# Modulation tiles of a four-layer network gathered in the first feed-forward, and identity turns behind six mean squares

## The edit

The plan of which step takes which half tile of the modulation is rewritten. Before, layer 0's feed-forward took 32 half tiles, one a step; layer 2's first projections (`m_in`) took two, and layer 1's feed-forward 14, in two parts each. Now layer 0's feed-forward takes all 48, up to two a step, and the other two places none. They go round three accumulators in place of one, the columns of a block are summed a step later there, and the gains of even and odd layers have places of their own. Layer 2's feed-forward keeps its tiles. `stay_awake` adds 20 to 30 turns of the identity on TensorE, into a bank that nothing reads then, behind six of the mean squares.

```diff
+    two, one = blocks(0, 10, 12) + blocks(1, 0, 4) + blocks(2, 0, 10), blocks(1, 4, 12)
+    shared = [key for g in range(8) for key in two[4 * g:4 * g + 2] + one[2 * g:2 * g + 2] + two[4 * g + 2:4 * g + 4]]
...
-            phase("m_in", tiles=(1,) + (2,) * 4 + (4,), halves=(0,), mods=blocks(2, 9, 10), at=(3, 4), **base)
+            phase("m_in", tiles=(1,) + (2,) * 4 + (4,), halves=(0,), **base)
...
-        spread = layer == 1
-        in_ff1, at1, in_ff2, at2 = {
-            0: (blocks(0, 10, 12) + blocks(1, 0, 6), range(16), blocks(1, 6, 12) + blocks(2, 0, 2), range(16)),
-            1: (blocks(2, 2, 5) + [(2, 5, 0)], range(1, 15, 2), [(2, 5, 1)] + blocks(2, 6, 9), range(0, 14, 2)),
-            2: (blocks(2, 10, 12) + blocks(3, 0, 6), range(16), blocks(3, 6, 12), range(12)),
-            3: ((), (), (), ())}[layer]
-        phase("ff1", tiles=(2,) * 16, mods=in_ff1, at=at1, spread=spread, **base)
-        phase("to_h", tiles=((0,) * 7 + (4,)) * 2, splits=16, mods=in_ff2, at=at2, spread=spread, src="ff", gate=5, name="ff2", **base)
+        in_ff1, in_ff2, per1, per2 = {
+            0: (shared[:24], shared[24:], [1, 2, 2, 1] * 4, [1, 2, 2, 1] * 3 + [2, 2, 1, 1]),
+            2: (blocks(2, 10, 12) + blocks(3, 0, 6), blocks(3, 6, 12), 1, [1] * 12 + [0] * 4)}.get(layer, ((), (), 1, 1))
+        lag = range(16) if layer == 0 else ()
+        phase("ff1", tiles=(2,) * 16, mods=in_ff1, per=per1, lag=lag, **base)
+        phase("to_h", tiles=((0,) * 7 + (4,)) * 2, splits=16, mods=in_ff2, per=per2, lag=lag[:15], src="ff", gate=5, name="ff2", **base)
...
-        acc = bias
+        ff_acc = (bias, work[:, 4, :].rearrange("p (v n) -> p v n", v=2), work[:, 5, :].rearrange("p (v n) -> p v n", v=2))
...
+            def stay_awake(n):
+
+                for _ in range(n):
+                    nc.tensor.transpose(PS[:, 7, 0:P], ident[:, :], ident[:, :])
...
+                        elif not ph["final"]:
+                            stay_awake(30 if ph["squares"] == "joined" else w // 128 * 2 + 16)
...
+            behind = []
+
             def steps_of(ph):
+                lag = ph["layer"] == 0 and (ph["kind"] == "ff1" or ph.get("src") == "ff")
                 for i, st in enumerate(ph["steps"]):
                     if split_before_mods(ph, st):
                         split_w(st["s"] + 1)
-                    for key, ks in st["parts"] if not st["late"] else ():
-                        last = [None, None] if ks[0] == 0 else last
-                        mod_tile(key, st, last, ks)
+                    for key in st["mods"][:1] if not st["late"] else ():
+                        mod_tile(key, [None, None])
                     split_w(st["s"] + 1)
+                    if behind:
+                        mod_columns(behind.pop())
+                    for key in st["mods"][1:]:
+                        mod_tile(key, [None, None])
                     yield i, st, st["u"]
-                    if not st["late"]:
+                    if lag and i < 15:
+                        behind.append(st)
+                    elif not st["late"]:
                         mod_columns(st)
```

More of the change, by code:

```diff
@@ L58, in make_plan @@
     bank_of, nth = [], []
-    n = dict(s=0, u=0, x=0, norm=0, nrm=0, sq=0, sq7=0, head=0, mu=0, turn=0)
+    n = dict(s=0, u=0, x=0, norm=0, nrm=0, sq=0, sq7=0, head=0, mu=0, turn=0, carried=[])
     used = [0] * 4
@@ L70, in add_units, with phase @@
             n["u"] += 1
-    def phase(kind, tiles=(), units=0, mods=(), per=1, at=None, splits=0, extra=None, banks=(0, 1, 2, 3), halves=(), spread=False, **kw):
+    def phase(kind, tiles=(), units=0, mods=(), per=1, at=None, splits=0, extra=None, banks=(0, 1, 2, 3), halves=(), lag=(), **kw):
         ph = dict(kind=kind, norm=n["norm"], head=n["head"], x=n["x"], s=n["s"], u=n["u"], mu=n["mu"], **kw)
         mods = list(mods)
-        steps, rest = [], None
+        steps = []
+        count = (lambda i: per[i]) if isinstance(per, list) else (lambda i: per if at is None or i in at else 0)
         for i, e in enumerate(tiles):
-            st = dict(i=i, s=n["s"] if e is not None else None, u=n["u"], units=e or 0, mods=[], modu=None, modkey=None, parts=[], late=False,
+            st = dict(i=i, s=n["s"] if e is not None else None, u=n["u"], units=e or 0, mods=[], modu=None, modkey=None, late=False,
                       half=i in halves, extra=(extra or {}).get(i, ()))
@@ L80, in phase @@
             add_units((e or 0) + len(st["extra"]), banks)
[L81 to L87, removed]
+            st["mods"], mods = mods[:count(i)], mods[count(i):]
+            full = [key for key in st["mods"] if key[2]]
+            if i in lag:
+                full, n["carried"] = n["carried"], full
+            assert i in lag or not n["carried"]
             if full:
@@ L91, in phase @@
             steps.append(st)
-        assert not mods and rest is None
+        assert not mods
         add_units(units, banks)
@@ L166, in make_plan @@
             n["norm"] += 1
-    return phases, bank_of, nth
+    return phases, bank_of, nth, shared
 def build(nc, io):
-    plan, bank_of, nth = make_plan()
+    plan, bank_of, nth, shared = make_plan()
     ctx = ExitStack()
@@ L210, in build @@
         mod = sb("mod", [P, 2, 48, 2])
-        gain = sb("gain", [P, 2, KC, 2])
+        gain = sb("gain", [P, 2, 2, KC, 2])
         sink = sb("sink", [P, 16])
@@ L491, in build @@
                 after = None if st["s"] is None else split_raw.get(st["s"] + 1)
[L492 to L497, removed]
+                for t in ([after] if split_before_mods(ph, st) else []) + [mod_raw[key] for key in st["mods"][:1]] + [
+                        after] + [mod_raw[key] for key in st["mods"][1:]]:
+                    give_back(t)
         slot_of, follows, holder = [], [], [None] * SLOTS
@@ L614, in build, with acc_of @@
         mod_unit_of = {st["modkey"][:2]: st["modu"] for ph in plan for st in ph["steps"] if st["modkey"]}
-        mod_before = {}
-        before = None
+        def acc_of(key):
+            if key[:2] == (0, 3):
+                return second_acc
+            return ff_acc[shared.index(key) // 2 % 3 if key in shared else 0]
+        mod_before, users = {}, []
         for ph in plan:
@@ L619, in build @@
                 for key in st["mods"]:
[L620 to L623, removed]
+                    if key[2] == 0 and key not in by_pe and key[:2] != (0, 3):
+                        same = [other for other in users if acc_of(other) is acc_of(key)]
+                        if same:
+                            mod_before[key] = mod_unit_of[same[-1][:2]]
+                        users.append(key)
         late_step = next(st for ph in plan for st in ph["steps"] if st["late"])
-        def acc_of(key):
-            return second_acc if key[:2] == (0, 3) else acc
         def mod_vectors(key):
@@ L1595, in _ @@
                             nc.scalar.activation(Bc[:, :, :], Bc[:, :, :], ACT.Exp, scale=-1.0).then_inc(s_gr, 1)
-                            act.wait_ge(s_mcsum, ph["steps"][4]["modu"] + 1)
+                            act.wait_ge(s_mcsum, ph["mu"])
                             act.wait_ge(s_dec, 16)
@@ L1783, in split_half, with mod_tile @@
                                 w_h[:, n % 2, c].bitcast(F32), ALU.subtract).then_inc(s_wl, 1)
-            def mod_tile(key, st, last, ks=range(4)):
+            def mod_tile(key, last, ks=range(4)):
                 layer, b, half = key
@@ L1834, in mod_columns @@
                     step(ins)
-                    out = gain[:, which, :, 0:nv]
+                    out = gain[:, layer % 2, which, :, 0:nv]
                     step(V.tensor_scalar(out, m[:, 24 * which + 8:24 * which + 16, 0:nv], 1.0, None, ALU.add))
@@ L1904, in scaled @@
                     ins = V.scalar_tensor_tensor(out=nrm[:, j % 2, c], in0=h[:, k, c],
-                                                 scalar=gain[:, ph["which"], k, s:s + 1],
+                                                 scalar=gain[:, ph["layer"] % 2, ph["which"], k, s:s + 1],
                                                  in1=rs[:, c], op0=ALU.mult, op1=ALU.mult)
@@ L1978, in _ @@
                     for key in b1["mods"]:
-                        mod_tile(key, b1, [None, None])
-                    mod_tile(b3["mods"][0], b3, [None, None])
+                        mod_tile(key, [None, None])
+                    mod_tile(b3["mods"][0], [None, None])
                     mod_columns(b1)
-                    mod_tile(b3["mods"][1], b3, [None, None])
+                    mod_tile(b3["mods"][1], [None, None])
                     mod_columns(b0)
@@ L1994, in _ @@
                         dve.wait_ge(s_mcol, mod_unit_of[2, 3] + 1)
-                        step(V.tensor_tensor(gain[:, 0, :, 0], gain[:, 0, :, 0], vec[:, V_FIN:V_FIN + KC], ALU.mult))
+                        step(V.tensor_tensor(gain[:, 0, 0, :, 0], gain[:, 0, 0, :, 0], vec[:, V_FIN:V_FIN + KC], ALU.mult))
```

(3 more changed lines are left out.)

## What the kernel has to compute

```python
mod = silu_c @ w_mod[l] + b_mod[l]              # (1024) @ (1024, 6144), every layer
mod_c = silu_cc @ w_mod[l] + b_mod[l]           # the same for the context
sh1, sc1, g1, sh2, sc2, g2 = jnp.split(mod[:, None, :], 6, axis=-1)
...
a = modulate(rms_norm(h, norm1_g[l]), sh1, sc1)
...                                             # the mixer: attention, mLSTM, ...
h = h + g1 * mix
h = h + g2 * sq_relu_mlp(modulate(rms_norm(h, norm2_g[l]), sh2, sc2), w_ff1[l], w_ff2[l])

def sq_relu_mlp(h, w1, w2):                     # 1024 -> 4096 -> 1024
    return jnp.square(jax.nn.relu(h @ w1)) @ w2
```

## Baseline

| what | value |
|---|---|
| median of three runs | 2269.53 us (2269.21 to 2269.83) |
| profiled execution, its own time | 2270.17 us |
| its span | 2268.4 us |
| granted TensorE clock, mean of the span | 0.982 |
| TensorE busy | 2165.1 us (95%) |
| VectorE busy | 1642.1 us (72%) |
| ScalarE busy | 886.1 us (39%) |
| GpSimd busy | 716.1 us (32%) |
| one split (line 1774), mean of the kernel | 1436 ns |
| granted clock, 438 to 446 us and 446 to 470 us (layer 0's second norm) | 0.81 and 0.92 |

### Its profile

One profiled execution on the slowest core, in us unless ns is written; L12 is line 12 of the kernel. 1 busy time (PEld: TensorE's weight loads), 2 busy tenths in 40 slices (PEclk: granted clock), 3 DMA queues, 4 the chain that ended last, 5 costly groups with the idle time before them and its releaser, 6 DMA issues.

```text
span 2268.4 us, 31329 instructions
## 1 busy us (share of the span) xinstructions
PE 2165.1 (95%) x12512; PEld 1826.2 (81%) x12512; DVE 1642.1 (72%) x2368; ACT 886.1 (39%) x1345; POOL 716.1 (32%) x455
## 2 busy tenths in 40 slices
PE   6999999999999989998998899999999999999997
PEld 3887777788888778898987787777888887859997
DVE  6565667997768995767999876768877684685443
ACT  3323333222333342444443446753223333364453
POOL 0000210232344620212454373333333455213344
PEclk9999999999999999999998999999999999999999
DMA  9432234455555463354765542123655553514552
GB/s 327 138 102 75 66 97 163 149 169 183 192 195 188 167 201 103 120 169 147 254 231 174 161 149 84 66 75 98 199 185 190 184 190 86 122 38 138 178 186 75
DMA packets 268024, 341.14 MB, mean 150 GB/s; under 512 B 31056, under 2 KB 181464, under 8 KB 267624
## 3 DMA queue, kind: packets, MB, share of 16 engines
q1 hardware_dynamic: 266704, 334.92, 46.0%
q10 hardware_dynamic: 1176, 4.23, 0.6%
HBM read 338.04 MB, written 1.08 MB: 150 GB/s over the span
## 4 chain that ended last, share of the span: by engine, by line
PE 81%; DVE 10%; issue 4%; ACT 3%; POOL 2%; DMA 1%; SPq 0%; DVEq 0%; ACTq 0%; POOLq 0%
PE PS L745 23%; PE PS L747 22%; PE PS L746 22%; DVE bias L1804 3%; DVE w_l L1774 3%; PE PS L850 1%; PE PS L795 1%; PE PS L796 1%; PE PS L800 1%; PE PS L1168 1%; PE PS L985 1%; DVE work L1904 1%; PE PS L994 1%; PE PS L1008 1%; POOL a_l L2424 1%
## 5 line engine op out<-in xcount | busy, mean ns | idle before, releaser
L745 PE MATMUL PS<-a_h,w_h 128*128 128x512 f32 (+1 forms) x2624 | 910.9, 347 | 29.2 <-DVE w_l L1774 20.2
L746 PE MATMUL PS<-a_l,w_h 128*128 128x512 f32 (+1 forms) x2624 | 897.7, 342 | 0.0
L747 PE MATMUL PS<-a_h,w_l 128*128 128x512 f32 (+1 forms) x2624 | 897.6, 342 | 0.0
L1774 DVE TENSOR_TENSOR w_l<-ring,w_h 128x1024 fp32r<-128x1024 f32 (+1 forms) x416 | 580.3, 1436 | 172.5 <-ACT w_h L1367 171.7
L1367 ACT ACTIVATE w_h<-ring 128x1024 fp32r<-128x1024 f32 (+1 forms) x416 | 409.0, 1033 | 526.6 <-PE PS L747 523.5
L745 PEld LDWEIGHTS PS<-a_h,w_h 128*128 128x128 f32 x2624 | 502.3, 191 | 115.8 <-issue 32.0
L747 PEld LDWEIGHTS PS<-a_h,w_l 128*128 128x128 f32 x2624 | 502.2, 191 | 56.6
L746 PEld LDWEIGHTS PS<-a_l,w_h 128*128 128x128 f32 x2624 | 502.6, 192 | 53.0
L1804 DVE SCALAR_TENSOR_TENSOR bias<-ring,silu,bias 128x512 f32<-128x512 f32 x518 | 452.5, 924 | 4.2 <-DMA ring<-in_w_mod 0.5
L2424 POOL TENSOR_TENSOR a_l<-hid,a_h 128x2048 fp32r<-128x2048 f32 (+1 forms) x60 | 228.2, 3804 | 253.1 <-ACT a_h L1391 253.1
L2439 POOL TENSOR_TENSOR hid<-hid 128x256 f32<-128x256 f32 (+1 forms) x128 | 171.0, 1338 | 409.4 <-ACT hid L1349 409.4
(11 more groups left out here) (221 smaller groups left out, 2564.2 us busy)
## 6 DMA issues: line engine op xcount, KB each, us to landing
ring<-in_w_ff SPq DMA_DIRECT2D x64, 1024.0 KB, 5.5
ring<-in_ffn_w SPq DMA_DIRECT2D x64, 1024.0 KB, 5.4
ring<-in_w_mod SPq DMA_DIRECT2D x48, 1024.0 KB, 5.2
ring<-in_ada_w SPq DMA_DIRECT2D x48, 1024.0 KB, 5.2
ring<-in_w_in SPq DMA_DIRECT2D x42, 1024.0 KB, 5.4
ring<-in_mlstm_w_in SPq DMA_DIRECT2D x12, 1024.0 KB, 6.0
ring<-in_w_o SPq DMA_DIRECT2D x8, 1024.0 KB, 5.4
ring<-in_w_attn_out SPq DMA_DIRECT2D x4, 1024.0 KB, 5.9
```

What stands on the lines that cost most here:

```text
L745: nc.tensor.matmul(out, stat[0], mov[0], start=start, stop=False, **kw)
L746: nc.tensor.matmul(out, stat[0], mov[1], start=False, stop=False, **kw)
L747: return nc.tensor.matmul(out, stat[1], mov[0], start=False, stop=stop, **kw)
L1774: V.tensor_tensor(w_l[:, n % 2, c], ring[:, slot_of[split_raw[n]], c], w_h[:, n % 2, c].bitcast(F32), ALU.subtract).then_inc(s_wl, 1)
```

## Measured

Slower: a run takes 0.91% more time than it did.

The changed kernel took 2291.55 us (median of four runs, 2289.08 to 2291.73) against 2269.68 us for the kernel before on the same chip: the ratio is 1.0091, with a 95% interval from 1.0076 to 1.0105. It is slower by 22 us; 2280 was forecast, with a range from 2252 to 2308.

The account below looks back on a forecast made before the run. TensorE was taken to bound almost all of the kernel, with VectorE becoming layer 0's limit. Layer 0 +38, layer 1 -21 and the turns -6 gave +11 us: 2280 us, range 2252 to 2308.

Parts of the forecast that it names:

- Layer 0's cost: Layer 0's feed-forward: the 16 added tiles overflow VectorE's free time, 58 us at most, put at +38 us.
- 113 us of multiplications: Layer 0's feed-forward, VectorE: 16 added tiles of eight operations, 128 at 0.88 us each.
- 11 us of column sums: Layer 0's feed-forward, VectorE: eight more column sums of two vectors, 8 x 2 x 0.69 us.
- all 66 us of its idle time: Layer 0's feed-forward: VectorE's free 66 us, claimed usable through the three accumulators and the lag.
- the overflow of 58 us: Layer 0's feed-forward: VectorE's added work beyond its free time, 113 + 11 - 66 = 58 us at most.
- the discount of 20: Layer 0's feed-forward: overflow put at 38 us, not 58, because GpSimd's 152.58 us beside VectorE do not grow.
- Layer 1's gain: Layer 1's feed-forward, losing 14 tiles: can gain the distance to layer 3, 226 - 199 = 27 us; 21 taken.
- The deduction of 6 us: Layer 1's feed-forward: gain taken as 21 us, not 27, because it also sums squares for the joined norm.
- The identity turns: TensorE behind six norms' means: turns fill idle gaps and raise the clock, about 1 us each, 6 us gained.
- The strongest rival of the forecast: Layer 0's added operations 0.67 us each, splits 1.44, gains whole: -14 us, 2255 us; faster by over 0.2% had 0.33.

## Review

### Why the prediction was wrong in its size, and right in its direction

**The main cause.** The kernel became 22 us slower because layer 0's feed-forward, which TensorE had bounded, became bounded by VectorE. From mean square to mean square it took 438.8 us in place of 375.6. VectorE's busy time there rose from 308.5 us to 419.4. Some 80 of the 419.4 us are waits for GpSimd's operations: with GpSimd's work there cut to 8 columns and all of VectorE's kept, VectorE was busy for 339.8 us, the stretch took 381.5 us, and the kernel 2232.1 us. Most of that hold was there before (some 74 us, against some 88 in the changed kernel, both estimated from operations that did and did not overlap GpSimd's), so most of the rise is the work moved here, put on an engine that GpSimd already held. With half of the moved tiles' multiplications left out, VectorE had 46.6 us less and the stretch was 38.5 us shorter.

TensorE shows the same loss from its side: it stood idle for 50.1 us in place of 10.6, and its busy time rose from 364.4 us to 388.9 at a granted clock of 0.94 in place of 0.99. With GpSimd's work cut the same instructions took it 374.1 us at 1.00. The clock was low in stretches in which TensorE waited: 0.77 from 680 to 710 us, where it was busy for 17.66 of 30 us. What the lower clock cost by itself no run separates.

**Layer 0's cost: forecast +38 us, measured +63.** This is the term that failed. The prediction took 113 us of multiplications and 11 us of column sums as VectorE's added work, set all 66 us of its idle time against them, and cut the overflow of 58 us to 38, since GpSimd's time does not grow (it was 154.6 us before and 142.8 after). VectorE's busy time rose by 110.9 us, near the 104 that 124 less the discount of 20 amounts to. But its idle time fell by 46.9 us only, and 110.9 - 46.9 = 64 us is the loss.

- All 66 us of VectorE's idle time were counted as usable, and 19.6 us of the stretch stayed idle. That is the largest part of the miss; 11.4 us of it stand in front of splits, waiting for ScalarE's rounding.
- The discount of 20 us came to 13. The added multiplications took 93.8 us in place of 113, and the splits 17.6 us less than before (107.8 to 90.2). Against that stands the addition of the bias, which had no term in the sum: its 23 instructions took 28.9 us, where 15 had taken 3.7 before and the same 23 took 5.2 with GpSimd's work cut.

In that loss are some 10 us that are order, not amount: a block's turn against the identity waited until the block before had left the two PSUM banks. With a second pair of banks the stretch took 429.3 us and the kernel 2281.4. And TensorE itself got about 6 us more to do there, since the eight moved blocks bring 64 turns along; the stretch with GpSimd's work cut, 381.5 us, is that much longer than the 375.6 before. What is left, some 47 us by this estimate, is VectorE's time and GpSimd's hold on it.

**Layer 1's gain: forecast 21 us, measured 36.** The direction was right, the term was mis-sized. The prediction took it as the distance between layer 1's feed-forward and layer 3's, less 6 us. That distance (layer 3 gathers nothing) was read from two stretches that were not cut at the same marks: 226 against 199 us, 27. From mean to mean they are 230.1 and 195.7, which is 34 us. The deduction of 6 us for the squares that layer 1 also sums was groundless: the layer came to 193.8 us, level with layer 3, with TensorE busy for 190 of 193. Without the turns behind the mean it took 195.2 us, so the gathering alone gave 35.

**The identity turns: forecast 6 us, measured about 3.** Without them the kernel took 2294.0 us in place of 2291.55, and the two intervals overlap (1.0076 to 1.0105 with, 1.0089 to 1.0123 without), so this worth is not clear of noise. The turns raise the clock: behind layer 0's second mean the products follow every 0.23 us in place of 0.43. Where 512 columns are normed this buys almost nothing, as VectorE delivers a chunk every 1.71 us, and TensorE, once fast, waits for it; layer 2's feed-forward took 367.6 us before, and 367.6 with the turns and 367.5 without them in the changed kernel.

**The sum.** Two errors ran against each other: layer 0 lost 25 us more than forecast and layer 1 gained 15 more, so it is luck that the total was missed by only 11.6 us. The turns add 3. The two tiles that left layer 2's projections had no term and gave some 2.6 us (that stretch took 273.8 us before and 271.2 in the changed kernel without turns); the start, which nothing changed, took 1.4 us more. Together that is +11.8.

The strongest rival of the forecast had the added operations at 0.67 us each and the splits back at 1.44 us, for a gain and 2255 us. These two came close: the added multiplications took 0.73 us each (93.8 us for 129) and the splits 1.45. What it lacked were the bias additions held by GpSimd and the idle time that could not be used.

**The mechanism of the hold.** The Trainium skill says, in "SBUF — State Buffer", section "Who interferes with whom", that a VectorE instruction with two SBUF inputs contends with a GpSimd instruction that reads SBUF, that the ports they share are an exclusive lock, and that the order of issue decides which of the two is blocked. The trace agrees: an addition of 128 x 8 elements, 0.17 us elsewhere, took 3.57 us and ended with GpSimd's subtraction, at 666.45 and 666.43 us, while the pair of column sums from PSUM just ahead of it ran through the start of that subtraction and took 1.28 us. Over the stretch a column sum took 0.68 us beside GpSimd's operations and 0.68 us away from them.

### What to carry to other kernels

Before work is moved to the stage with the most free time, add to the receiver's own work the time that other engines hold it, and do not count all of its idle time as usable: here VectorE's 340 us with GpSimd's work cut fitted under TensorE's 374, and with GpSimd's hold they were 419. Small operations that follow the moved work belong in the sum too. Cut stages to be compared at the same instruction, a mean square here, not at round times. A filler that keeps a clock up is worth only what the next input, arriving at its own pace, lets the faster engine use.

### What the runs showed of the hardware that was not expected

- A VectorE instruction that GpSimd holds can cost many times its own work: 3.57 us for 0.17 us. Seven of the 23 bias additions in layer 0's feed-forward took 3.14 to 4.50 us, each ending with a GpSimd operation; all 23 took 28.9 us, and 5.2 with GpSimd's operations cut to 8 columns. Column sums that read PSUM took 0.68 us with or without GpSimd beside them.
- Turns of 128 x 128 of the identity kept the granted clock up. In the 14 us from the first product of layer 2's feed-forward on, the clock was 0.84 before (1558 to 1572 us), 1.00 in the changed kernel (1583 to 1597 us) and 0.88 in the changed kernel without the turns (1584 to 1598 us). Layer 2's feed-forward was no shorter for it.
